# Keeping the first half's keys and values in DRAM instead of recomputing them, in a hybrid decoder layer

**Trace summary.** One profiled execution on the slowest core, in us unless ns is written; L12 is line 12 of the kernel. 1 busy time (PEld: TensorE's weight loads), 2 busy tenths in 40 slices (PEclk: granted clock), 3 DMA queues, 4 the chain that ended last, 5 costly groups with the idle time before them and its releaser, 6 DMA issues.

```text
span 4693.4 us, 63148 instructions; the slowest of 8 cores (4658.4 to 4693.4 us)
## 1 busy us (share of the span) xinstructions
PE 4219.0 (90%) x23034; PEld 2058.0 (44%) x23034; DVE 1754.6 (37%) x3401; ACT 1450.4 (31%) x2688; POOL 109.0 (2%) x209
## 2 busy tenths in 40 slices
PE   1798978999975879999995999999999799999996
PEld 1344434544432334444442444566544344444443
DVE  1154535642355555530013212433222555555002
ACT  2332324420242334420032101566401444444000
POOL 0000000000000000000000000000000000000000
PEclk9899989999987889999997999999999899999998
DMA  8957651246453353334474342101333633433444
GB/s 174 163 94 145 143 116 30 55 99 121 118 120 73 72 103 77 72 62 82 109 171 103 73 89 48 28 15 26 82 72 72 179 72 79 83 72 61 81 101 144
DMA packets 46442, 432.18 MB, mean 92 GB/s; under 512 B 5152, under 2 KB 5184, under 8 KB 19136
## 3 DMA queue, kind: packets, MB, share of 16 engines
q0 software_dynamic: 25488, 328.22, 37.0%
q1 hardware_dynamic: 20656, 99.93, 6.6%
HBM read 718.57 MB, written 37.77 MB: 161 GB/s over the span
## 4 chain that ended last, share of the span: by engine, by line
PE 76%; DMA 14%; DVE 5%; issue 2%; ACT 1%; SPq 0%; DVEq 0%; POOL 0%; ACTq 0%; POOLq 0%
PE ps L737 24%; PE ps L753 12%; PE ps L529 8%; PE ps L540 8%; PE ps L507 4%; DMA sb_wslot<-w_ada 3%; PE ps L687 3%; PE ps L661 3%; DMA out<-sb_scr 3%; PE ps L454 3%; PE ps L646 2%; PE ps L647 2%; DMA sb_wslot<-w_ag 2%; DVE sb_xtr L1023 2%; DMA sb_mrg<-x 2%
## 5 line engine op out<-in xcount | busy, mean ns | idle before, releaser
L737 PE MATMUL ps<-sb_mrg,sb_wslot 128*128 128x512 bf16 x5632 | 1230.3, 382 | 12.9 <-ACT sb_scr L979 12.5
L737 PEld LDWEIGHTS ps<-sb_mrg,sb_wslot 128*128 128x128 bf16 x5632 | 554.5, 99 | 685.9 <-issue 31.2
L529 PE MATMUL ps<-sb_big,sb_wslot 128*128 128x512 bf16 x2048 | 467.4, 382 | 32.8 <-DMA sb_wslot<-w_ag 31.6
L753 PE MATMUL ps<-sb_wslot,sb_big 128*128 128x512 bf16 x2048 | 466.8, 382 | 19.2 <-DMA sb_wslot<-w_down 10.7
L540 PE MATMUL ps<-sb_big,sb_wslot 128*128 128x512 bf16 x2048 | 462.9, 379 | 0.0
L1378 DVE SCALAR_TENSOR_TENSOR sb_scr<-sb_scr,sb_cols 128x512 f32<-128x512 f32 x352 | 264.5, 752 | 453.1 <-ACT sb_scr L979 447.1
L978 ACT ACTIVATE sb_scr<-ps 128x512 f32<-128x512 f32 x352 | 210.4, 598 | 650.9 <-PE ps L737 629.7
L529 PEld LDWEIGHTS ps<-sb_big,sb_wslot 128*128 128x128 bf16 x2048 | 200.6, 99 | 275.2 <-issue 40.7
L753 PEld LDWEIGHTS ps<-sb_wslot,sb_big 128*128 128x128 bf16 x2048 | 201.6, 99 | 266.0 <-issue 28.5
L540 PEld LDWEIGHTS ps<-sb_big,sb_wslot 128*128 128x128 bf16 x2048 | 200.4, 98 | 241.6
L878 ACT ACTIVATE sb_scr<-ps 128x512 f32<-128x512 f32 x128 | 76.5, 597 | 684.8 <-PE ps L529 684.7
(11 more groups left out here) (223 smaller groups left out, 4166.4 us busy)
## 6 DMA issues: line engine op xcount, KB each, us to landing
sb_wslot<-w_up POOLq DMA_DIRECT2D x44, 2048.0 KB, 12.7
sb_wslot<-w_ada POOLq DMA_DIRECT2D x24, 2048.0 KB, 18.5
sb_wslot<-w_down POOLq DMA_DIRECT2D x28, 1408.0 KB, 9.5
sb_wslot<-w_uv POOLq DMA_DIRECT2D x16, 2048.0 KB, 16.2
sb_wslot<-w_ag POOLq DMA_DIRECT2D x16, 2048.0 KB, 14.5
sb_wslot<-w_bg POOLq DMA_DIRECT2D x16, 2048.0 KB, 12.7
sb_scr<-x SPq DMA_DIRECT2D x24, 1024.0 KB, 7.3
sb_wslot<-w_out POOLq DMA_DIRECT2D x8, 2048.0 KB, 12.4
```

What stands on the lines that cost most here:

```text
L529: ins = e.matmul(pg, lhsT=wv[:, kc, 256 + oc * 128:256 + (oc + 1) * 128], rhs=h[:, :, kc, :], start=(kc == 0), stop=(kc == KC - 1))
L737: ins = e.matmul(out, lhsT=wv[:, kc, c0:c0 + 128], rhs=mrg[:, kc, t * 512:(t + 1) * 512], start=(kc == 0), stop=(kc == KC - 1))
L753: ins = e.matmul(out, lhsT=gT(DOWN_ROWS[k0 + k])[:, n * 128:(n + 1) * 128], rhs=wv[:, k, :], start=(k0 + k == 0), stop=(k0 + k == FC - 1))
```

**Timings so far.**

| what | value |
|---|---|
| time, median of 3 runs | 4715.0 us |
| lowest of the 3 | 4697.35 us |
| the profiled execution, its own time | 4694.96 us |
| its span (slowest core) | 4693.4 us |
| TensorE (PE) busy | 4219.0 us, 90% |
| VectorE (DVE) busy | 1754.6 us, 37% |
| ScalarE (ACT) busy | 1450.4 us, 31% |
| mean DMA traffic | 92 GB/s |
| chain that ended last | PE 76%, DMA 14%, DVE 5% |

**Computes.**

```python
def mla_attention(q_lat, kv_lat, k_pe, positions, q_norm_g, w_uq, kv_norm_g, w_ukv):
    B, S, _ = q_lat.shape                                  # S = 2048, 16 heads
    q = (rmsnorm(q_lat, q_norm_g) @ w_uq).reshape(B, S, MLA_HEADS, QK_NOPE + QK_ROPE)
    kv = (rmsnorm(kv_lat, kv_norm_g) @ w_ukv).reshape(B, S, MLA_HEADS, QK_NOPE + V_HEAD)
    ...
    k_nope, v = kv[..., :QK_NOPE], kv[..., QK_NOPE:]       # 128 and 128 columns of each head
    ...
        s = jnp.einsum('bqhd,bkhd->bhqk', qb, k).astype(jnp.float32) * scale
        ...
        s = jnp.where(causal[None, None], s, -1e30)
        p = jax.nn.softmax(s, axis=-1).astype(v.dtype)
        return jnp.einsum('bhqk,bkhd->bqhd', p, v)
```

**Change tried.** In block 0 each head's keys and values (with the column of ones) are stored to DRAM once they are complete. In block 1 the projections of the first two tiles of every head are left out; one DMA for the keys and one for the values load them into the same buffers, on SyncE's queue, after the attention of head h - 2 has left the buffer (for heads 0 and 1, after the ones have been set). The first score of a head waits for the loaded keys, the first attend step for the loaded values. The modulation accumulators and the small identity and row tiles move to the halves of `kpe_dup` and `kvgT` that block 0 does not use.

```diff
--- before.py
+++ after.py
@@ -84,7 +84,7 @@
         if h % 2 == 0:
             yield "rope", h, 0
             yield "rope", h, 1
-        for kt in range(nk512):
+        for kt in range(2 * blk, nk512):
             yield "keys", h, kt
             yield "values", h, kt
 
@@ -197,6 +197,8 @@
     out_d = dt("out", [S, D], F32, "ExternalOutput")
     gg_d = nc.dram_tensor("gg_scr", [2, D], F32).ap()
     h1_d = nc.dram_tensor("h1_scr", [NTT, 128, KC * 128], BF16).ap()
+    keys_d = nc.dram_tensor("keys_scr", [16, 128, NT], BF16).ap()
+    values_d = nc.dram_tensor("values_scr", [16, 128, 8 * 129], BF16).ap()
 
     sb = lambda name, shape, ty: nc.alloc_sbuf_tensor("sb_" + name, shape, ty)
     cols = sb("cols", [128, NCOL], F32)
@@ -251,8 +253,8 @@
     KV = ((scr[:, 4096:6144], scr[:, 6144:8208].rearrange("p (k d) -> p k d", k=16)),
           (xtr[:, 6144:8192], xtr[:, 8192:10256].rearrange("p (k d) -> p k d", k=16)))
     gg1b = xtr[:, 0:4096].bitcast(F32)
-    acca = [xtr[:, 8224:9248].bitcast(F32), xtr[:, 9248:10272].bitcast(F32)]
-    identf, grow = xtr[:, 7968:8224].bitcast(F32), xtr[0:16, 7712:7968].bitcast(F32)
+    acca = [kpe_dup[:, 1024:2048].bitcast(F32), kvgT[:, 0, 1024:2048].bitcast(F32)]
+    identf, grow = kvgT[:, 1, 1024:1280].bitcast(F32), kvgT[0:16, 1, 1280:1536].bitcast(F32)
     y1 = big[:, :].bitcast(F32).rearrange("p (n o) -> p n o", n=8)
     hb = [[scr[:, 1032 * (2 * p + gv):1032 * (2 * p + gv) + 1028].bitcast(F32) for gv in range(2)] for p in range(2)]
     yb = [[scr[:, 4128 + 1024 * (2 * p + gv):5152 + 1024 * (2 * p + gv)].bitcast(F32) for gv in range(2)] for p in range(2)]
@@ -289,6 +291,8 @@
         [dsig("%s%d" % (n, b)) for b in range(2)] for n in ("h1_stored", "h1_loaded", "x1_stored", "gate2_loaded"))
     x1_in, out_st = ([dsig("%s%d" % (n, b)) for b in range(3)] for n in ("x1_loaded", "out_stored"))
     w_in = [dsig("weights%d_loaded" % i) for i in range(3)]
+    keys_out, values_out, keys_in, values_in = (
+        [dsig("%s%d" % (n, b)) for b in range(2)] for n in ("keys_stored", "values_stored", "keys_loaded", "values_loaded"))
 
     loads = load_order()
     slot_of = dict(loads)
@@ -641,7 +645,9 @@
                     if kb == 0:
                         e.wait_ge(*dve_t.at("nope", blk, h, t))
                         e.wait_ge(*dve_t.at("rope", "add", blk, pr, t))
-                    if kb % 4 == 0:
+                    if blk == 1 and kb == 0:
+                        e.wait_ge(*keys_in[hd].at(h))
+                    elif kb % 4 == 0 and kb // 4 >= 2 * blk:
                         e.wait_ge(*dve_t.at("keys", blk, h, kb // 4))
                     e.matmul(out[:, c0:512], lhsT=KV[hd][0][:, ks], rhs=QnT[hd][:, qsl], start=True, stop=False)
                     ins = e.matmul(out[:, c0:512], lhsT=kpe_dup[:, ks], rhs=Qr[pr % 2][hd][:, qsl], start=False, stop=(i < 0))
@@ -654,7 +660,9 @@
                     if kb == 0:
                         open_bank(banks[0])
                         open_bank(banks[1])
-                    if kb % 4 == 0:
+                    if blk == 1 and kb == 0:
+                        e.wait_ge(*values_in[hd].at(h))
+                    elif kb % 4 == 0 and kb // 4 >= 2 * blk:
                         e.wait_ge(*act_t.at("values", blk, h, kb // 4))
                     e.wait_ge(*act_t.at("exp", blk, k))
                     for s in range(max(kb - (nkb - 4), 0), 4):
@@ -919,8 +927,10 @@
                     e.activation(out=ptile[k % 6][:, c0:512], in_=psum["score", blk, k][:, c0:512], func=AF.Exp, scale=SCALE).then_inc(
                         *act_t.inc("exp", blk, k))
                 elif what == "values":
-                    if h >= 2 and t == 0:
+                    if h >= 2 and t == 2 * blk:
                         e.wait_ge(*group.at("attended", blk, h - 2, 1))
+                        if blk == 0:
+                            e.wait_ge(*values_out[h % 2].at(h - 2))
                     e.wait_ge(*group.at("values", blk, h, t))
                     e.activation(out=KV[h % 2][1][:, 4 * t:4 * t + 4, 0:128], in_=psum["values", blk, h, t].rearrange("p (i d) -> p i d", i=4),
                                  func=AF.Copy).then_inc(*act_t.inc("values", blk, h, t))
@@ -1286,6 +1296,8 @@
                 elif what == "keys":
                     if blk == 0 and h == 1 and t == 0:
                         e.wait_ge(*gg_out.at(0))
+                    if blk == 0 and h >= 2 and t == 0:
+                        e.wait_ge(*keys_out[hd].at(h - 2))
                     e.wait_ge(*group.at("keys", blk, h, t))
                     e.tensor_copy(out=KV[hd][0][:, tsl], in_=psum["keys", blk, h, t]).then_inc(*dve_t.inc("keys", blk, h, t))
                 elif what == "attend" and step[3] == step[4] - 1:
@@ -1542,6 +1554,28 @@
             if blk == 1:
                 e.wait_ge(*dve_u.at("gated", 1, 15, 1))
             e.dma_start(out=posi, in_=pos_d[:, blk * NT:(blk + 1) * NT].partition_broadcast(128)).then_inc(*pos_in.inc(blk))
+            for h in range(16):
+                keys, values = KV[h % 2][0][:, 0:NT], KV[h % 2][1][:, 0:8, :]
+                kept = values_d[h].rearrange("p (k d) -> p k d", k=8)
+                if blk == 0:
+                    e.wait_ge(*dve_t.at("keys", 0, h, 1))
+                    if h >= 2:
+                        e.wait_ge(*keys_out[h % 2].at(h - 2))
+                        e.wait_ge(*values_out[h % 2].at(h - 2))
+                    e.dma_start(out=keys_d[h], in_=keys).then_inc(*keys_out[h % 2].inc(h))
+                    e.wait_ge(*act_t.at("values", 0, h, 1))
+                    e.dma_start(out=kept, in_=values).then_inc(*values_out[h % 2].inc(h))
+                else:
+                    e.wait_ge(*keys_out[h % 2].at(h))
+                    e.wait_ge(*values_out[h % 2].at(h))
+                    if h < 2:
+                        e.wait_ge(*pool_t.at("ones", 1, 1))
+                    else:
+                        e.wait_ge(*group.at("attended", 1, h - 2, 1))
+                        e.wait_ge(*keys_in[h % 2].at(h - 2))
+                        e.wait_ge(*values_in[h % 2].at(h - 2))
+                    e.dma_start(out=keys, in_=keys_d[h]).then_inc(*keys_in[h % 2].inc(h))
+                    e.dma_start(out=values, in_=kept).then_inc(*values_in[h % 2].inc(h))
             e.wait_ge(*group.at("nope", blk, 15, 1))
             e.wait_ge(*gg_out.at(0))
             e.dma_start(out=gg1b, in_=gg_d[0:1, :].partition_broadcast(128)).then_inc(*gg1_in.inc(blk))
```

**Estimate beforehand.** The prediction took TensorE to bound block 1's attention. From an undisturbed time of about 4697 us it took 28 us for the removed tiles, giving 4669, with all traffic hidden; it expected a median of 4673 us, range 4652 to 4702.

**Outcome.** The kernel needs nearly the same time, 0.38% less.

The kernel after takes 4687.62 us (median of 12 runs); the ratio to the kernel before is 0.9962, 95% interval 0.9949 to 0.9975, so about 18 us less (12 to 24, by 4700 us). Some executions held a die of four cores at a lower clock, four of these 12 and one of the three behind the 4715.0 us before; ratios, and the single times under the experiments, leave them out, and the other eight times after have a median of 4682.25 us. The time lies in the forecast range, but the saving is about two thirds of the 28 us that were summed up. The profiled execution has 4681.28 us, its slowest core a span of 4679.7 us.

What follows compares the result with a forecast made beforehand.

Steps and rivals of the forecast that it cites:

- the forecast range: Whole kernel: expected to take 4652 to 4702 us, with a median of 4673 us.
- the 28 us that were summed up: Block 1's attention: 32 tiles of keys and values at 0.87 us of TensorE each, 27.8 us saved.
- Where the work lay and its price: Block 1's attention, bounded by TensorE (98.91 of 100 us busy): a tile costs 0.87 us, 32 tiles 27.8 us.
- Its aside: Start of block 1's attention: one or two more microseconds may go, as four tiles no longer precede the first score.
- The failed step: Block 1's attention: work taken from TensorE shortens the stage, 27.8 us; copies taken from VectorE and ScalarE count for nothing.
- the term of the sum: Block 1's attention: the 28 us taken off the undisturbed time before of about 4697 us.
- That all the traffic is hidden: Block 0's 16 stores and block 1's 16 loads, 0.5 MB and about 4 to 8 us each, cost no time.
- The strongest way to a slower kernel: Block 1: loads late behind weight loads, 5 us stall for each of 16 heads, 4750 us; slower by over 2%: 0.02.
- That moved accumulators and later stages do not matter: Outside block 1's attention: moved accumulators change addresses, not work, and later stages stay as they are.

**Why the prediction was right in direction and too high in the saving.**

**What the kernel gained, and from what.** The change makes the kernel faster by 0.38% (ratio 0.9962, interval 0.9949 to 0.9975, about 18 us), because 32 tiles of keys and values, 28.85 us of TensorE's busy time, are gone from the second half's attention. That stage got shorter by 21.54 us only, since TensorE's idle time in it rose from 8.68 to 15.99 us. The waits that the profile lists within the stage, 8.5 and 16.0 us, account for that time.

**Where the work lay and its price: right.** The prediction held that TensorE bounds this stage and read 0.87 us for a tile from start to start, 27.8 us in all. The windows show 28.85 us less busy time. Its aside that one or two microseconds more may go at the stage's start fits too: the first score came 7.77 us after the start instead of 11.65, and the two tiles that no longer stand ahead of it (it says four) make 1.7 us of that.

**The failed step: that work taken from TensorE shortens the stage by as much, and that copies on the other engines count for nothing.** It rested on ScalarE being busy for 67 of 100 us and VectorE for 39. Those are averages. Before the first attend of a query tile can write its output banks, VectorE has to scale the previous tile's rows out of them, and that took until 1.55 us after the tile's last attend. In this time the program issues three scores of 0.43 us each, 1.3 us, and the attend started 0.36 us after the scaling ended: TensorE stood for about 0.6 us. In the same way a score waits for a bank of a rotary projection until VectorE's last addition from it is done. In the kernel before, a projection stood ahead of the three scores or among them, and scores of full width followed the second rotary projection. With fewer projections spread evenly, one run of three scores in a pair of heads was left bare, and the second rotary projection came to stand ahead of narrow scores: the waits of attends came to 5.5 us instead of 1.3 (the profile puts them down to ScalarE, but the exponentials that these attends use were done before the waits began), with 0.9 us more under VectorE's own name, and the waits of scores to 4.0 us instead of 1.3. So the term of the sum was 21.5, not 28.

That this is the cause was shown by order alone: with two of the remaining projections put into each run of three scores, and the same matmuls and transfers, the stage took 374.2 us instead of 383.8, with 8.04 us idle and the attends' waits back at 1.3 us. That it is VectorE which the attends wait for is read from the order of events in the traces; no run made the scaling itself shorter. Putting the remaining projections back at their old places was not enough, 381.8 us with 14.05 us idle: the scores' waits fell to 1.4 us, but another run of three scores was left bare, and the attends' waits rose to 6.8 us.

**That all the traffic is hidden: right.** Keys and values of a head, allowed 4 to 8 us together, were loaded by two transfers that landed in 2.6 to 4.0 us each (medians, from issue), the longest in 8.8, and no matmul waited for one. Some stores were slower than allowed, up to 16.7 us, but a buffer is written again only some 23 us after its store begins, and no wait for a store shows. With stores and loads left out and zeros in their place, idle time stayed at 16.24 us. The strongest way to a slower kernel, stalls of 5 us a head behind the weight loads, did not occur.

**That moved accumulators and later stages do not matter: not contradicted.** With the stores and the moved accumulators, but all projections made again, the kernel took 4702.6 and 4702.7 us beside 4703 to 4733 us of the kernel before, and the first half's attention was no longer than before.

**What stays open.** Between the stage's 21.5 us and the 18 us of the whole kernel lies no shown cause: the interval, 12 to 24 us, holds both. In the two profiled executions the mean span of the eight cores fell by 13.0 us (4680.5 to 4667.5), but stages that wait for weights scatter by more than the difference: the first half's first branch (gMLP) takes 253 to 270 us on the eight cores of one execution of the kernel before.

**What to carry to other kernels.**

Before work is taken from the engine that bounds a stage, look at what stands on either side of it: independent matmuls between a producer and its consumer are also the cover for the slower engine's latency, and what is left has to be placed again. A follower engine at 39% of its time on average can be the limit for a microsecond at a fixed place in every second head; the view of waits after the change, with the number of times beside the microseconds, finds such places. Where an instruction waits for several engines, the view names the last event, which need not be the one that held it: look up in the program which result it uses, and in the timeline when that was ready. The Trainium skill, "Perfetto Trace Analysis", section "Optimization Strategy", asks to find the gaps on the engine that is being optimised and what blocks them. Here that led to 9.6 us of stage by order alone.

**What the runs showed of the hardware.**

The reloads of 256 KB took 2.6 to 3.0 us and those of 258 KB 2.9 to 4.0 us (medians) beside a stream of weights, with the stage at 53 GB/s after. Stores of 258 KB took 3.9 us from the even heads' buffer and 8.7 us from the odd heads' (medians). With all stores and loads left out the stage was no shorter (385.85 us against 383.83). VectorE's read of two output banks, two scalings of 0.42 us with a reciprocal of 0.16 us ahead of each, took until 1.55 us after the last matmul that wrote them.
